# Transposing an expert's hidden rows behind the next expert's last up unit instead of behind its sixth

## What was changed

The call of `transpose_h(e)` moves out of `up`, where it came after the unit u == 5, to between `up(e + 1, ...)` and `down(e, ...)`. This is so in the loop and in the one pair behind it, 15 places in all; the last expert, which has that order already, stays as it is.

```diff
@@ -2728,8 +2728,6 @@
                                                             xeT[:, half, q, 32 * g:32 * g + 32], m[:, :, kk, 256 * j:256 * j + 256],
                                                             start=(q == 0), stop=(q == KD - 1))
                         last.then_inc(s_u, 1)
-                        if w0 and u == 5:
-                            transpose_h(e)
 
                 def down(ex, e, w0):
                     pe.wait_ge(s_ha, ex + 1)
@@ -2762,8 +2760,10 @@
                     for x in range(2):
                         e = pair * 2 + x
                         up(e + 1, e, 8, 1 - x)
+                        transpose_h(e)
                         down(e, e, 16)
                 up(NE - 1, NE - 2, 8, 1)
+                transpose_h(NE - 2)
                 down(NE - 2, NE - 2, 16)
                 transpose_h(NE - 1)
                 down(NE - 1, NE - 1, 8)
```

## The program it belongs to

```python
def ec_moe(x, w_router, w_gate, w_up, w_down):
    ...
    aff = jax.nn.softmax((xt @ w_router).astype(jnp.float32), axis=-1)
    gates, idx = lax.top_k(aff.T, C)
    xe = xt[idx]
    h = jax.nn.silu(jnp.einsum('ecd,edf->ecf', xe, w_gate)) * jnp.einsum('ecd,edf->ecf', xe, w_up)
    ye = jnp.einsum('ecf,efd->ecd', h, w_down) * gates[..., None].astype(x.dtype)
    out = jnp.zeros_like(xt).at[idx.reshape(-1)].add(ye.reshape(-1, D))
```

## The kernel as it stood

| | |
|---|---|
| time, median of 3 | 2962.98 us (2962.26 to 2964.23) |
| time of the profiled execution | 2964.23 us |
| its span | 2962.5 us |
| its mean granted TensorE clock | 0.98 |
| TensorE matmuls (PE) busy | 2797.9 us, 94% |
| VectorE (DVE) busy | 1092.6 us, 37% |
| ScalarE (ACT) busy | 611.1 us, 21% |
| GpSimd (POOL) busy | 602.2 us, 20% |
| expert matmuls of up, line 2727 | 340.1 + 330.1 us |
| expert matmuls of down, line 2747 | 172.9 + 164.3 us |
| DMA rate from 2000 to 2950 us | mean 389 GB/s |

### One profiled run, no edit

How to read it: one execution, slowest core, us unless ns; L and a number is a source line. 1 busy time by engine, 2 the same in 40 slices (tenths; PEclk the granted TensorE clock), 3 DMA queues, 4 the chain that set the end, 5 groups by cost and what they waited for, 6 DMA issues and landing times. The chain is left out here.

```text
span 2962.5 us, 53948 instructions
## 1 busy us (share of the span) xinstructions
PE 2797.9 (94%) x19063; PEld 1395.3 (47%) x19063; DVE 1092.6 (37%) x2185; ACT 611.1 (21%) x1806; POOL 602.2 (20%) x969
## 2 busy tenths in 40 slices
PE   8999999999999999999788999999999999999997
PEld 4544455555666666567465445432223232322332
DVE  1145444421674575476675424411111111111100
ACT  4100455412213312321411011321111111111100
POOL 1444111104214222420530000211111111112111
PEclk9999999999999999999899999999999999999998
DMA  7663100021211110200413636799999999999996
GB/s 250 217 217 133 53 29 29 11 94 57 58 44 50 44 52 28 72 19 22 157 44 129 255 142 234 296 424 412 387 400 394 396 402 396 408 386 400 392 412 211
DMA packets 170388, 603.95 MB, mean 204 GB/s; under 512 B 16527, under 2 KB 81895, under 8 KB 116455
## 3 DMA queue, kind: packets, MB, share of 16 engines
q1 hardware_dynamic: 163175, 587.58, 51.4%
q0 software_dynamic: 6912, 12.59, 2.5%
HBM read 554.14 MB, written 45.98 MB: 203 GB/s over the span
## 5 line engine op out<-in xcount | busy, mean ns | idle before, releaser
L2727 PE MATMUL psum<-wbuf 128*32 128x512 f32 x2976 | 340.1, 610 | 24.7 <-issue 22.9
L1444 PE MATMUL psum<-xT,wbuf 128*128 128x512 f32 x720 | 340.9, 611 | 0.3 <-PEq L828 0.3
L2727 PE MATMUL psum<-x,wbuf 128*32 128x512 f32 x3024 | 330.1, 592 | 0.0
L715 POOL COPY wbuf<-xT 128x16 f32 x533 | 114.1, 214 | 775.1 <-issue 462.8
L715 DVE COPY wbuf<-xT 128x16 f32 x500 | 94.5, 190 | 337.5 <-issue 336.6
L2727 PEld LDWEIGHTS psum<-wbuf 128*32 128x32 f32 x2976 | 96.1, 113 | 252.4 <-issue 252.4
L2727 PEld LDWEIGHTS psum<-x,wbuf 128*32 128x32 f32 x3024 | 97.9, 110 | 226.6 <-issue 226.6
L1444 PEld LDWEIGHTS psum<-xT,wbuf 128*128 128x128 f32 x720 | 133.2, 194 | 126.9 <-issue 121.8
L2747 PE MATMUL psum<-x,hT 128*32 128x512 f32 x1584 | 172.9, 592 | 0.0
L715 ACT COPY wbuf<-xT 128x16 f32 x503 | 111.3, 221 | 275.7 <-issue 272.8
L2747 PE MATMUL psum<-wbuf,hT 128*32 128x512 f32 x1488 | 164.3, 597 | 2.0 <-DVE hT L2808 2.0
(11 more groups left out here) (330 smaller groups left out, 3572.7 us busy)
## 6 DMA issues: line engine op xcount, KB each, us to landing
x<-in_w_down SPq DMA_DIRECT2D x66, 1024.0 KB, 11.0
wbuf<-in_w_gate SPq DMA_DIRECT2D x65, 1024.0 KB, 9.3
wbuf<-in_w_up SPq DMA_DIRECT2D x65, 1024.0 KB, 11.7
x<-in_w_gate SPq DMA_DIRECT2D x63, 1024.0 KB, 8.8
x<-in_w_up SPq DMA_DIRECT2D x63, 1024.0 KB, 11.2
wbuf<-in_w_down SPq DMA_DIRECT2D x62, 1024.0 KB, 11.2
wbuf<-in_w_in SPq DMA_DIRECT2D x16, 2048.0 KB, 8.7
wbuf<-weight_sums SPq DMA_DIRECT2D x16, 2048.0 KB, 9.1
```

What stands on the lines that cost most here:

```text
L715: last = copy(k.xeT[:, half, :, t:t + 1], k.mixT[:, :, cols][:, :, bass.ds(r, 1)])
L1444: last = nc.tensor.matmul(ps[:, b, 0:SS_], wg[:, m % 2, d, h * P:(h + 1) * P], k.xT[:, d, SP_:T], start=(d == 0), stop=(d == KD - 1))
L2727: last = nc.tensor.matmul(ps[32 * j:32 * j + 32, g, :].rearrange("p (x n) -> p x n", x=2), xeT[:, half, q, 32 * g:32 * g + 32], m[:, :, kk ...
```

## On the chip

Run time went up by 0.58%.

The changed kernel takes 2980.99 us (median of 4, 2979.10 to 2981.68) against 2963.61 us (median of 4) for the kernel before beside it: a ratio of 1.0058, 95% interval 1.0046 to 1.0070. It is slower by 17.4 us. The changed kernel ran 21 times in all: twenty executions took 2975.06 to 2983.76 us, and one, at a mean granted clock of 0.93, took 3081.83 us and is in none of the figures.

A forecast was written before the change was run, and what follows sets the result against it. TensorE was taken to set the pace in the expert stage; 15 waits of 0.76 us added 11.4 us, to 2974.4 us. The forecast was 2974.5 us, range 2969 to 2987 us, with slower at 0.89.

The forecast's parts named there:

- What bounds the stage: Expert stage: TensorE sets the pace, its matmuls running back to back with no wait for a 2 MB weight unit.
- The added wait, 0.76 us in each place: Head of `down`, 15 moved places: it starts 1.57 us after the transposes start instead of 0.81, waiting for the copies.
- the sum: Expert stage, all 15 moved places: 15 x 0.76 = 11.4 us added, giving 2974.4 us.
- A dip of the clock behind each wait, one chance in ten: Blocks behind each new wait: lower granted clock costs 1.7 us each, about 3000 us in all; one in ten.
- The strongest way to not slower: 3.88 us gap at each pair's turn: if code fetching runs ahead during new waits, seven gaps go, about 2947 us.
- Silu and the product of the next expert: Next expert: both start later by about the two copies, but are wanted only after `down`, some 20 us on.

## Afterwards

### Why the prediction was right, with one term too small

**The cause.** Moved from behind the sixth unit of `up` to the head of `down`, the transposes have no work of TensorE behind them. TensorE waits until VectorE has copied the turned rows to hT. In the profiles the time from the start of the transposes to the next matmul went from 0.81 us to 1.80 or 1.81 us in most places (23 of the 30 in two profiles), and over 15 places from 12.1 to 27.1 us: 15.0 us. With one unit left between transposes and `down` the kernel took what it took before (ratio 0.9998, interval 0.9987 to 1.0009). With one more copy on ScalarE and on VectorE ahead of each copy to hT, `down` began 0.47 us later in the loop than in the changed kernel, the amount by which the copy that it needs was delayed. With only ScalarE's half waited for at the head of `down`, it began 0.51 us earlier. These three show the wait to be the cause, and not the place of the transposes. Two comparisons of the changed kernel gave 1.0058 (1.0046 to 1.0070) and 1.0044 (1.0030 to 1.0059); 15.0 us of 2963.6 is 1.0051, inside both. The means of all executions of these two kernels but the one of 3081.83 us, 25 of the changed kernel and 34 of the kernel before, are 2980.9 and 2965.5 us: 15.3 us apart, with a standard error of 0.7 us.

**What bounds the stage: right.** The prediction held that TensorE sets the pace in the expert stage and that every wait of it lengthens the run. Outside the starts of `down`, the turns of the loop and the last expert, the stage takes 957.2 to 957.7 us in all eight profiles, those of this change and of the kernels that vary it.

**The added wait, 0.76 us in each place: too small.** It was 1.00 us. The prediction added 0.91 us to the start of VectorE's copy, 0.56 us of copy, and 0.10 us from there to the first matmul. The first two are right. The third was read from the last expert, which stands in straight code behind the loop. In the loop it is 0.34 us. There, by the code, TensorE's stream has register arithmetic for the values of later waits between the wait for the copies and the first matmul. With the order of the waits turned, so that this arithmetic comes first, the 0.34 us became 0.14, and the loop was no slower than straight code. The one moved place that lies in straight code came out at 1.57 us, the predicted figure to the digit. So 14 x 0.24 = 3.4 us of the sum were missing: 11.4 predicted, 15.0 shown, and the rest is in a few starts of 1.83 to 1.89 us in the first profile. The Trainium skill, "Perfetto Trace Analysis", section "Summary: the profiler window per engine type", counts semaphore propagation among what the profile hides for VectorE, for ScalarE and for TensorE. The rows agree as far as they go: in straight code 0.10 us pass between the end of VectorE's copy and the matmul that it releases, and 0.05 us behind ScalarE's copy where that alone is waited for; they do not tell what fills them.

**The first profiles agreed with the sum by luck.** The stage was 11.2 us longer in them, next to the 11.4 of the prediction. But 15.0 us of starts stood against 2.2 us less at the turns of the loop and 1.7 us less behind the last expert, where the first execution of before had met a slower clock. A second profile of the kernel before took 1043.0 us for the stage, 14.4 us less than a second one of the changed kernel. The forecast time of 2974.5 us is 6.5 us short of the measured 2981.0. Of that 3.6 us are the starts; 0.6 us is the kernel before, 2963.6 in place of 2963.0, and the rest lies outside the starts, where executions of one program differ by as much.

**The 8.3 us ahead of the stage: no sign that they belong to the change.** The prediction had nothing for it, rightly. Over eight profiles that part took 1915.8 to 1924.5 us. The two of the kernel before lie 4.8 us apart, the two of the changed kernel 4.7, and the slowest kernel of all, the one with one more copy ahead of each, had the shortest. The first difference between the first two profiles is a block at 15 us, of 7.11 us before and 9.13 us after, with weight loads 0.43 us apart in the one from the start and 0.86 us apart for the first 4 us in the other. In the second profiles it was the other way round, 8.86 us before and 7.11 us after. The granted clock reads 1.00 over these 4 us in all four, so the cause of the two lengths stays open.

**A dip of the clock behind each wait, one chance in ten: it did not come.** The granted clock was 1.00 around the wait looked at, and the blocks of 96 matmuls behind all 15 took 10.51 us against 10.48 before; even behind 1.40 us of idle time, with one more copy, they took 10.51. The prediction drew the danger from the last expert, where 7.05 us followed a wait of 2.00 us. In the second profile of the same kernel 5.36 us followed the same 2.00 us. The turns of the loop, with 3.7 to 4.1 us idle, show both outcomes too: of 48 in eight profiles, the block behind three took 5.36 us, behind the others 6.66 to 8.30 us. The Trainium skill, "TensorE: Matmul & The Clock Gate", section "What's actually happening", calls the number of slow matmuls of one and the same kernel run-variable. These rows agree, with 5.36 and 7.05 us behind one and the same wait.

**The strongest way to not slower: it did not happen.** The prediction asked whether TensorE fetches code in the gap of 3.9 us at each turn of its loop, and whether the new waits let that run ahead. The gaps at the turns are 22.9 us in both, six of them and not the seven that the prediction counted. What TensorE does in them no run here settled.

**Silu and the product of the next expert, later but free: right.** TensorE waited for such a product once, for 1.8 us, in the kernel before and in the changed one alike; the rest of the stage did not change.

**Left open.** Why the six blocks behind the turns of the loop cost 47.0 us when `down` waits at its head for ScalarE's half alone, and 40.5 us when the waits for the copies stand last (32.2 us would be six blocks at full clock), was not tried. Chance alone does not look like it: all twelve blocks in the two profiles of the changed kernel took 6.85 to 7.05 us, and of the twelve in those of the kernel before five took 6.7 to 6.85, six 7.8 to 8.0 and one 5.36. So a little of the 0.6 to 2.3 us by which the turns were cheaper after the change may be the change's own; the spacing of the turns, which it lengthens, is a candidate that no run tested. The share of each run's time that this makes, up to 6.4 us, is of the size of what those two reorderings gain, so their gain is read from the starts and not from the medians.

### What to carry to other kernels

A result that travels TensorE, PSUM, another engine's copy, SBUF and back to TensorE needs one piece of independent TensorE work behind its producer; here 5.2 us of matmuls covered 1.0 us, and the earlier of two such places gained nothing over the later. Take the price of a wait from a place in the same kind of code: in a loop, arithmetic for later waits may stand behind the wait, and turning their order took 0.19 us off each start of `down` in the loop. Before a difference of half a per cent is put down to a stage, compare the stage across two profiles of the same program.

### What the hardware showed that was not expected

- One program, profiled twice, differed by 4.7 or 4.8 us in 1920 us. The idle time of 2.00 us at one place was followed by full clock in one execution and by a block 1.7 us longer in the other.
- At the turns of the loop TensorE is idle for 3.7 to 4.1 us. In three of 48 the granted clock stayed at 1.00 through the gap and the block behind it; where it was looked at in the others, it fell to 0.50.
- Two copies of 128x384 from PSUM on VectorE, each shown as 0.56 or 0.55 us, start 0.47 us apart: the second costs 0.47 us and not its shown length.
- From ScalarE's copy to the matmul 0.22 us passed in the loop where it alone was waited for, from VectorE's 0.34 us where both were, with the same order of waits otherwise. In straight code the two are 0.05 and 0.10 us. What makes these differences was not tried.
